# Second layer's stick-breaking attention: mask in the scores' matmuls, three one-bank units a head, keys' input made by halves, no zero fills

**Trace summary.** One profiled execution on the slowest core, in us unless ns is written; L12 is line 12 of the kernel. 1 busy time (PEld: TensorE's weight loads), 2 busy tenths in 40 slices (PEclk: granted clock), 3 DMA queues, 4 the chain that ended last, 5 costly groups with the idle time before them and its releaser, 6 DMA issues.

```text
span 3281.9 us, 46793 instructions
## 1 busy us (share of the span) xinstructions
PE 3087.5 (94%) x19356; PEld 2705.6 (82%) x19356; DVE 1866.0 (57%) x2744; ACT 1279.3 (39%) x2185; POOL 617.9 (19%) x630
## 2 busy tenths in 40 slices
PE   7999999999999979888999989898999999999998
PEld 6987878799999978888999987655788877878887
DVE  7675545546666562553666665786553544355353
ACT  4465545333233442553432335432432333243231
POOL 0002222123122240111321231211120211112020
PEclk9899989999999998899999999999999999999999
DMA  3210000034544421003445452100232222322222
GB/s 104 78 41 33 1 1 1 34 116 136 196 158 152 150 66 49 1 1 110 129 161 193 135 177 90 52 1 16 74 100 92 98 96 77 103 77 89 98 92 88
DMA packets 79652, 284.40 MB, mean 87 GB/s; under 512 B 8496, under 2 KB 9392, under 8 KB 78672
## 3 DMA queue, kind: packets, MB, share of 16 engines
q1 hardware_dynamic: 79440, 281.41, 25.7%
HBM read 275.02 MB, written 6.36 MB: 86 GB/s over the span
## 4 chain that ended last, share of the span: by engine, by line
PE 78%; DVE 11%; ACT 4%; DMA 4%; issue 2%; POOL 1%; DVEq 0%; SPq 0%; ACTq 0%; POOLq 0%
PE psum L347 54%; DMA araw<-d_ada 3%; DVE wlo L304 2%; PE psum L1195 2%; PE psum L382 2%; PE psum L841 2%; PE psum L1216 1%; DVE araw L428 1%; PE psum L1227 1%; DVE rdn L2629 1%; PE psum L1224 1%; PE psum L1899 1%; DVE mxw L2608 1%; PE psum L2553 1%; PE psum L784 1%
## 5 line engine op out<-in xcount | busy, mean ns | idle before, releaser
L304 DVE TENSOR_TENSOR wlo<-wraw,whi 128x1024 fp32r<-128x1024 f32 (+2 forms) x398 | 518.9, 1330 | 638.5 <-ACT whi L297 630.0
L297 ACT CAST whi<-wraw 128x1024 fp32r<-128x1024 f32 (+2 forms) x398 | 396.3, 1023 | 517.7 <-PE psum L347 480.3
L428 DVE CUSTOM_DVE_ANT_0 araw<-araw,cond 128x1024 f32<-128x1024 f32 x112 | 137.7, 1240 | 83.0 <-DMA araw<-d_ada 82.9
L347 PE MATMUL psum<-f0xh,whi 128*128 128x264 f32 x704 | 143.9, 286 | 7.8 <-DVE wlo L304 3.9
L347 PE MATMUL psum<-f1xh,whi 128*128 128x264 f32 x704 | 143.8, 286 | 7.6 <-DVE f1xl L542 3.9
L347 PE MATMUL psum<-f3xh,whi 128*128 128x512 f32 x352 | 139.8, 397 | 4.2 <-DVE f3xl L538 4.2
L347 PE MATMUL psum<-f2xh,whi 128*128 128x512 f32 x352 | 139.7, 397 | 4.2 <-DVE f2xl L538 4.2
L347 PE MATMUL psum<-f0xh,wlo 128*128 128x264 f32 x704 | 143.4, 285 | 0.0
L347 PE MATMUL psum<-f1xh,wlo 128*128 128x264 f32 x704 | 143.4, 285 | 0.0
L347 PE MATMUL psum<-f0xl,whi 128*128 128x264 f32 x704 | 143.0, 285 | 0.0
L347 PE MATMUL psum<-f1xl,whi 128*128 128x264 f32 x704 | 142.9, 284 | 0.0
(11 more groups left out here) (514 smaller groups left out, 8839.5 us busy)
## 6 DMA issues: line engine op xcount, KB each, us to landing
wraw<-d_w SPq DMA_DIRECT2D x357, 512.0 KB, 3.4
araw<-d_ada SPq DMA_DIRECT2D x112, 512.0 KB, 3.3
wraw<-d_w SPq DMA_DIRECT2D x32, 384.0 KB, 3.1
hn<-d_h SPq DMA_DIRECT2D x4, 528.0 KB, 7.5
hres<-d_h SPq DMA_DIRECT2D x1, 2112.0 KB, 8.3
spill<-hres SPq DMA_DIRECT2D x1, 2112.0 KB, 7.4
hres<-spill SPq DMA_DIRECT2D x1, 2112.0 KB, 8.4
cond<-d_cond SPq DMA_DIRECT2D x2, 1024.0 KB, 4.8
```

Of the source, the lines that this page charges most:

```text
L297: e.copy(whi[0:rows, n % NH, 0:kt * cols], wraw[0:rows, n % NR, 0:kt * cols]).then_inc(*w_hi.up(n))
L304: e.tensor_tensor(wlo[0:rows, n % NH, 0:kt * cols], wraw[0:rows, n % NR, 0:kt * cols], whi[0:rows, n % NH, 0:kt * cols].bitcast(F32), ALU. ...
L347: ins = e.matmul(psum[0:bw, b0 + nb * len(sl) + si, 0:ln], l_ if z == 2 else h_, (xp.lo if z == 1 else xp.hi)[:, k, o:o + ln], start=k == ...
L428: e.tensor_tensor_reduce(out=w, in0=w, in1=self.c[:, col, :], scale=1.0, scalar=0.0, op0=ALU.mult, op1=ALU.add, accum_out=ada[:, ly, blk, ...
```

**Starting point.**

- time, median of 2 runs: 3295.07 us (3288.09 to 3302.04)
- time of the profiled execution: 3283.76 us
- its span in the profile: 3281.9 us
- PE busy: 3087.5 us (94%)
- DVE busy: 1866.0 us (57%)
- ACT busy: 1279.3 us (39%)
- POOL busy: 617.9 us (19%)

**Reference program.**

```python
hn, kvn = rms_norm(h, norm_mix_g[1]), rms_norm(h, kv_norm_g)
q, k, v = heads(hn @ sb_wq), heads(kvn @ sb_wk), heads(kvn @ sb_wv)
z = einsum('bhqd,bhkd->bhqk', q, k) * dh ** -0.5
valid = key_pos[None, :] < q_pos[:, None]
log_1m = where(valid, log_sigmoid(-z), 0.0)
log_after = cumsum(log_1m, axis=3, reverse=True) - log_1m
w = where(valid, exp(log_sigmoid(z) + log_after), 0.0)
out = einsum('bhqk,bhkd->bhqd', w, v)
h = h + merge(out) @ sb_wo
```

**Modification.**

- The mask (-1e30) is added to the scores by a matmul of the identity as soon as they are made, so POOL's multiplication by a zero-one mask goes, and with it POOL's whole part in the attention. Softplus is now max(z, ln(1 + exp(min(z, 20)))): three DVE operations a unit (`bounded`, `log_`, `rest`) where there were four.
- A head's three units hold 432, 512 and 416 columns, one PSUM bank each; before, they held 432, 400 and 528 in one, one and two banks.
- ACT's order becomes logs of unit u+3, rounding of unit u+2, exponential of unit u.
- The low part of the queries multiplies only the 64 rows of its head, and the values are 64 columns wide and written to 64 rows of PSUM, so nothing has to be filled with zeros.
- The first half of the keys' input is written after the first of the two chunks of the last `sbq` pair, the rest after the second. DVE, no longer POOL, makes its low parts, with three buffers instead of two.
- Keys and values start as soon as their banks are free, not when all heads of the projection ahead have been read; the constants are loaded in the keys' projection, and the scores of the first three units are made between the two chunks of the last `sbv` pair.

```diff
-        vt = mem.right("vts", [128, 5, 8, 3, 64])
-
-        _lo, mem.lo = mem.lo, mem.hi
-        mem.hi = top0
+        vt = mem.right("vts", [128, 5, 16, 64])
+
+        _lo, mem.lo = mem.lo, mem.hi - 10240
+        v0 = mem.lo
+        assert _lo <= v0
         rts = mem.left("sbrt", [128, L])
-        nts = mem.left("sbnt", [128, 2, L])
+        nts = mem.left("sbnt", [128, 3, L])
...
+        UN = [[(2, 256, 272, 0), (3, 384, 144, 272), (4, 512, 16, 416)],
+              [(1, 128, 400, 0), (0, 0, 112, 400)],
+              [(0, 112, 416, 0)]]
+        UW, UO = [432, 512, 416], [928, 416, 0]
+        NS = 1360
+        units = [(hh, q) for hh in range(16) for q in range(3)]
+        NU = len(units)
+
+        kb_at = {kb: UO[q] + col for q in range(3) for kb, a, _, col in UN[q] if a == 128 * kb}
...
             rms_pe(e, "sb", L, sqs, 0)
 
-            def room(out):
-                def f(e, j):
-                    if j >= 2:
-                        e.wait_ge(*out.at(4 * (j - 2) + 3))
-                return f
-            lin_pe(e, "sbq", xq, 4, L, lambda e, k: e.wait_ge(*b_lo.at(0, k)), room(b_ql))
-            e.wait_ge(*b_ql.at(15))
-            lin_pe(e, "sbk", xq, 4, L, lambda e, k: e.wait_ge(*b_lo.at(1, k)), room(b_kl))
-            e.wait_ge(*b_kl.at(15))
-
-            def room_v(e, q):
-                if q >= 8:
-                    e.wait_ge(*b_v.at(q - 8))
-            lin_tok_pe(e, "sbv", xq, 4, L, lambda e, k: None, room_v)
+            def room_q(e, j):
+                if j >= 2:
+                    e.wait_ge(*b_ql.at(4 * (j - 2) + 3))
+
+            def room_k(e, j):
+                e.wait_ge(*(b_kl.at(4 * (j - 2) + 3) if j >= 2 else b_ql.at(4 * (j + 2) + 3)))
+            lin_pe(e, "sbq", xq, 4, L, lambda e, k: e.wait_ge(*b_lo.at(0, k)), room_q)
+            lin_pe(e, "sbk", xq, 4, L, lambda e, k: e.wait_ge(*b_lo.at(1, k)), room_k)
+            for j in range(4):
+                for n, k0, cnt in chunks_of("sbv", j):
+                    wh, wl, _ = w_view(n)
+                    e.wait_ge(*w_lo.at(n))
+                    for k in range(k0, k0 + cnt):
+                        for ti in range(5):
+                            o, ln, b = 128 * ti, min(128, L - 128 * ti), 3 * (j % 2) + ti // 2
+                            if k == 0 and ti % 2 == 0:
+                                e.wait_ge(*(b_v.at(j - 2, ti // 2) if j >= 2 else b_kl.at(4 * j + 11)))
+                            xh, xl_ = xq.hi[:, k, o:o + ln], xq.lo[:, k, o:o + ln]
+                            for z, (a_, w_) in enumerate([(xh, wh), (xh, wl), (xl_, wh)]):
+
+                                ins = e.matmul(psum[0:ln, b, 256 * (ti % 2):256 * (ti % 2) + 256], a_, w_[:, k - k0, :],
+                                               start=k == 0 and z == 0 and ti % 2 == 0, stop=k == 7 and z == 2,
+                                               skip_group_check=True)
+                    ins.then_inc(*w_used.up(n))
+                    if j == 3 and k0 == 0:
+                        e.wait_ge(*s_cst.at(1))
+                        e.wait_ge(*b_z1.at(0))
+                        for w in range(3):
+                            e.wait_ge(*b_v.at(2, w))
+                            scores_pe(e, w)
+
+        def scores_pe(e, w):
+
+            hh, q = units[w]
+            r = slice(64 * (hh % 2), 64 * (hh % 2) + 64)
+            for i, (kb, a, n, col) in enumerate(UN[q]):
+                o, kc, d = psum[:, w % 6, col:col + n], hh * L + 128 * kb, a - 128 * kb
+                e.matmul(o, Ks[:, kc:kc + 128], Qa[:, hh, a:a + n], start=i == 0, stop=False, skip_group_check=True)
+                e.matmul(o, Ks[r, kc:kc + 128], Ql[r, hh, a:a + n], start=False, stop=False, skip_group_check=True)
+                m = min(128 - d, n)
+                ins = e.matmul(psum[:, w % 6, col:col + m], identR[:, :], negm[:, d:d + m], start=False, stop=False,
+                               skip_group_check=True)
+            ins.then_inc(*s_z.up(w))
...
+            rounded(0, range(8))
+            for j in range(3):
+                splits_ahead(e, w_split_act, "sbq", j)
+                keep_keys(e, "sbq", j)
+            a, b = (n for n, _, _ in chunks_of("sbq", 3))
+            w_split_act(e, a + NH - 1)
+            rounded(1, range(4))
+            w_split_act(e, b + NH - 1)
+            rounded(1, range(4, 8))
+            keep_keys(e, "sbq", 3)
...
+            def tiles_(i, ks):
+                normed(i, ks[0])
+                for k in ks:
+                    if k < ks[-1]:
+                        normed(i, k + 1)
+                    e.wait_ge(*b_hi.at(i, k))
+                    e.tensor_tensor(xq.lo[:, k, :], nts[:, (8 * i + k) % 3, :], xq.hi[:, k, :].bitcast(F32),
+                                    ALU.subtract).then_inc(*b_lo.up(i, k))
...
+            tiles_(0, range(8))
+            for j in range(3):
+                splits_ahead(e, w_split_dve, "sbq", j)
+                rest_q(j)
+            a, b = (n for n, _, _ in chunks_of("sbq", 3))
+            w_split_dve(e, a + NH - 1)
+            tiles_(1, range(4))
+            w_split_dve(e, b + NH - 1)
+            tiles_(1, range(4, 8))
+            rest_q(3)
...
         def sbp_pool(e):
             rms_add(e, "sb", sqs)
-            for i in range(2):
-                for k in range(8):
-                    e.wait_ge(*b_hi.at(i, k))
-                    e.tensor_tensor(xq.lo[:, k, :], nts[:, k % 2, :], xq.hi[:, k, :].bitcast(F32), ALU.subtract).then_inc(*b_lo.up(i, k))
-            e.wait_ge(d_sp, 16)
-            e.wait_ge(*b_lo.at(1, 7))
-            e.memset(vt[:, 0:4, :, 1, :], 0.0).then_inc(*zeroed.up("vt", 0))
-            e.memset(vt[:, 4, :, :, :], 0.0).then_inc(*zeroed.up("vt", 1))
-            for p in range(2):
-
-                o = slice(64 - 64 * p, 128 - 64 * p)
-                e.wait_ge(*(b_zq.at(0) if p else zeroed.at("vt", 1)))
-                e.tensor_scalar(Ql[o, p::2, :], ones[o, 0:1].unsqueeze(1).broadcast_to((64, 8, L)), 0.0, None,
-                                ALU.mult).then_inc(*b_zq.up(p))
...
-        UN = [([(2, 256, 272, 0, 0), (3, 384, 144, 0, 272), (4, 512, 16, 0, 416)], 1, 432, 928),
-              ([(1, 128, 400, 0, 0)], 1, 400, 528),
-              ([(0, 0, 264, 0, 0), (0, 264, 264, 1, 0)], 2, 264, 0)]
...
-                        if a == first:
-                            m = min(128, n)
-                            ins = e.matmul(psum[:, bank, col:col + m], identR[:, :], negm[:, 0:m], start=False, stop=False,
-                                           skip_group_check=True)
...
-                        vz = vt[:, kb, hh // 2, hh % 2:hh % 2 + 2, :]
+                    for kb, a, n, col in UN[q]:
+                        rows = 128 if kb < 4 else 16
                         for half in (1, 0):
+
                             a0 = 264 * half
-                            a = max(a0, 128 * kb)
-                            if a >= a0 + 264:
-                                continue
-                            n, src = a0 + 264 - a, offs[kb] - so + a - 128 * kb
-                            ins = e.matmul(psum[:, 6 + half, a - a0:264], vz,
-                                           wtt[:, w % 2, src:src + n], start=kb == 2 and hh % 2 == 0, stop=False, skip_group_check=True)
+                            lo_, hi_ = max(a, a0), min(a + n, a0 + 264)
+                            if lo_ < hi_:
+                                ins = e.matmul(psum[r, 6 + half, lo_ - a0:hi_ - a0], vt[0:rows, kb, hh, :],
+                                               wtt[0:rows, w % 2, col + lo_ - a:col + hi_ - a], start=kb == 2, stop=False,
+                                               skip_group_check=True)
...
         def sba_act(e):
+            def logs(w):
+                _, _, _, zv, _, _ = unit(w)
+                e.wait_ge(*s_ax.at(w))
+                e.activation(zv, zv, ACT.Exp).then_inc(*s_ln.up(w, 0))
+                e.wait_ge(*s_ln.at(w, 0))
+                e.activation(zv, zv, ACT.Ln, bias=1.0).then_inc(*s_ln.up(w, 1))
+
+            def rounded(w):
+                hh, _, _, zv, hv, _ = unit(w)
+                e.wait_ge(*s_sp.at(w))
+                if hh >= 2:
+                    e.wait_ge(*s_c.at(3 * (hh - 2) + 2))
+                e.copy(hv, zv).then_inc(*s_h.up(w))
+
+
+            for w in range(3):
+                logs(w)
             e.wait_ge(*w_used.at(last_chunk("sbv", 3)))
-            e.copy(identR[:, :], ident).then_inc(*s_cst.up(0))
-            e.wait_ge(d_cb, 32)
-            e.copy(csr_[:, :], csb[:, :]).then_inc(*s_cst.up(1))
-            for u in range(-4, NU + 1):
-                if 0 <= u + 2 < NU:
-                    w = u + 2
-                    hh, q, ps_, nb, n, so, zv, mv, hv, _ = unit(w)
-                    e.wait_ge(*s_m.at(w, kbs[q][-1]))
-                    if hh >= 2:
-                        e.wait_ge(*s_c.at(3 * (hh - 2) + 2))
-                    e.copy(hv, zv).then_inc(*s_h.up(w))
```

(297 more changed lines are left out.)

19 lines of the change are left out of this document (6 added, 13 removed).

**Effect.** Run time went up by 1.7%.

The changed kernel takes 3344.46 us (median of 11 runs, 3327.25 to 3369.73), the kernel before beside it 3292.29 us: a ratio of 1.0174, 95% interval 1.0141 to 1.0207. It is slower by 1.7%, where 3209 us were forecast.

What follows compares the result with a forecast made beforehand. The prediction took PE to bound after the change; savings of 48 and 7 us in the attention and 10, 11 and 3 us in the projections sum to 79 us, from about 3288 to 3209 us, range 3180 to 3240 us.

Steps and rivals of the forecast that it cites:

- PE's work stays nearly the same: In the attention: PE's 42.35 us busy at 0.90 is 38 us of full clock in 50 us, about 9.2 us a head.
- A PE that no longer waits gets its full clock: In the attention: PE's clock assumed to rise from 0.90 to full, so that a head takes 9.1 us.
- The strongest way to miss: In the attention: PE keeps the reduced clock or switching 64/128 rows costs time; 10.6 us a head, whole saves 55 us, 3237 us.
- The round trip through POOL: In the attention: ACT waits for POOL's mask, 1.6 us a unit, then PE for ACT; removal takes heads from 12.1 to 9.1 us.
- The two terms of that 55: In the attention: sixteen heads at 9.1 instead of 12.1 us save 48 us; start-up under the values' projection saves 7 us.
- The projections: Before the attention: keys' input by halves 10 us, no fills and early keys and values 11 us, faster first low parts 3 us.
- the forecast sum: Whole kernel: all savings of attention and projections together, 79 us, with no work added to the path.

**Why the prediction was wrong: PE's work and its clock were priced without the changes of row width.**

The main cause of the measured outcome: the change multiplies the low part of the queries with 64 of PE's 128 rows, between matmuls that use all 128, six times a head. With the low part put back on 128 rows (ACT then writes the zeros that this needs), and all else of the change kept, the kernel took 3213.11 us beside 3292.73 us of the kernel before; as changed it took 3344.46 us. The 64 rows thus cost 131 us: PE loses time at each change of rows, and its granted clock falls from 1.00 to 0.50 for most of the attention.

- **PE's work stays nearly the same, 9.1 us a head at full clock: this step failed.** It took a 64-row matmul for the like of a 128-row one with as many columns. A head took 11.72 us at full clock, and 9.78 us with full rows (so 9.1 was 0.7 us low even without the narrow rows): 1.94 us a head, about 0.3 us for each of the six, or 31 us for 16 heads. The trace shows where: a 64-row matmul of 400 columns held PE for 0.37 us, a 128-row one for 0.18 us, and the matmuls ahead and behind lost up to 0.1 us each too. The Trainium skill, "TensorEngine Tiling (Array Packing)", section "Key Properties", says that changing the tiling mode drains TensorE. By that rule PE empties on the way in and on the way out, and for the rows the trace agrees, with these distances. For the columns there is less to see: 64-column weights among 128-column ones cost 0.3 us a head in all, for three groups of matmuls.
- **A PE that no longer waits gets its full clock: this step, unsaid in the sum, failed by more.** The clock fell to 0.50, 1.2 GHz, for most of the attention, although PE was busy 50 of 50 us, and a head took 20.7 us there. With full rows a PE that does not wait did get 1.00 all through. The profiled attention was 144 us longer than with full rows (300 us from the last matmul of the values to the first of the output projection, against 156 us); 31 us are the stops, so by estimate some 113 us are the clock. At about 9 us a head between the two clocks that is 12 to 13 of the 16 heads.
- **What lowered the clock is the changes of rows, not the number of columns that the 64-row matmuls have.** With the same 64-row matmuls grouped, 3 changes there and back a head instead of 6, the kernel took 3235.15 us and reached full clock in the second head. With full rows and six added 64-row matmuls of 8 columns a head, it took 3380.54 us, at half clock. With full rows and one change a head, to the 16 rows of the values' last keys, the clock was 1.00. The Trainium skill, "TensorE: Matmul & The Clock Gate", section "What's actually happening", has it that the throttled clock is the default and activity releases it. The runs do not go against that, but PE showed as busy 50 of 50 us at 0.50 and at 1.00 alike, so they cannot show what it is about a change of rows that lowers the clock: that stays open.
- **The strongest way to miss, as the prediction put it, named the right thing with a wrong price.** It had PE keep a reduced clock or lose time by switching between 64 and 128 rows, took 10.6 us a head for it and still forecast a gain of 55 us (and 3237 us, where 3288 less 55 is 3233). It was written as one or the other; in the runs the one came with the other, and 20.7 us a head are twice its price.
- **The round trip through POOL sets the pace before, and the change takes it away: right.** ACT's wait for POOL, 74.2 us, is gone, and with full rows a head takes 9.78 us instead of 12.1 us. From the values' last matmul to the output projection's first there are 156 us instead of 213 us, 57 us less; 55 us had been counted. The two terms of that 55 were both off and made up for each other: 2.3 us a head are 37 us, not 48, so the start and the end of the attention gave some 20 us, not 7.
- **The projections: right, a little too high.** With full rows the time from their first rounded input to their last matmul is 160 us (1113 to 1273 us) instead of 181 us (1108.5 to 1289.6 us), 21 us less where 24 us were counted.
- **The 64-column values: nearly harmless.** With them widened to 128 columns as well as the rows (which leaves out the output of every other head), the kernel took 3210.52 us, no different from 3213.11 us; with the values alone widened, the attention stayed at half clock.

So the forecast sum, 79 us, is close to what the change brings without its narrow rows (79.6 us), in part by luck, since terms that missed made up for each other; and the narrow rows, meant as no more than the same work, take it away and 52 us more. The kernel before, with nothing but the narrow rows and columns, took 3404.0 us, 3.35% more than without.

**What to carry to other kernels.**

Using half the rows of PE to save a zero fill is not free when full-row matmuls stand on both sides (here 131 us): price each change of rows by the distance between starts, and look at the granted clock. Where narrow matmuls are needed, put them side by side; grouping alone took the kernel from 3344 to 3235 us. A PE that shows as busy all the time need not be at full clock: here the same 50 of 50 us held 168 matmuls at 0.50 or 349 at 1.00. So look at the distances between the starts of its matmuls.

**What the runs showed of the hardware that was not expected.**

- 96 matmuls of 64 rows and 8 columns, adding zeros, moved the kernel with full rows from 3213.11 to 3380.54 us, and the granted clock of its attention from 1.00 to 0.53 (1350 to 1400 us), with PE busy 50 of 50 us in both.
- At half clock a head of the change takes 20.7 us, 1.77 times the 11.72 us at full clock; the time of the change varied from 3327 to 3370 us between runs, and its mean granted clock from 0.947 down to 0.933 with it.
- Weights of 64 columns between weights of 128 cost little: 9.78 us a head against 9.47 us (1298.19 to 1307.66 us of the chain) with all of them 128 wide.
